# Reordered first stages of a diffusion step: parameter loads, state-space tables and modulation chunks

**Profiler page.** One profiled execution on the slowest core, in us unless ns is written; L12 is line 12 of the kernel. 1 busy time (PEld: TensorE's weight loads), 2 busy tenths in 40 slices (PEclk: granted clock), 3 DMA queues, 4 the chain that ended last, 5 costly groups with the idle time before them and its releaser, 6 DMA issues.

```text
span 980.1 us, 14592 instructions
## 1 busy us (share of the span) xinstructions
PE 900.1 (92%) x5804; PEld 489.0 (50%) x5804; DVE 420.2 (43%) x1094; ACT 193.8 (20%) x414; POOL 7.4 (1%) x7
## 2 busy tenths in 40 slices
PE   3896998999998999999999999999989989989974
PEld 0565785455566655447635346336336335336432
DVE  4549999993012133337423343232232232232236
ACT  3133252010122200133211111201211211211202
POOL 0000000000000000000000000000000000000002
PEclk9988999899999899999999999999999999999997
DMA  9930112766051930300899999999999999999991
GB/s 320 347 124 1 44 44 94 288 244 235 1 207 36 396 115 1 128 29 37 358 420 411 426 426 426 426 426 427 427 425 427 425 426 426 427 426 419 391 400 67
DMA packets 53354, 272.54 MB, mean 278 GB/s; under 512 B 5730, under 2 KB 18440, under 8 KB 24992
## 3 DMA queue, kind: packets, MB, share of 16 engines
q1 hardware_dynamic: 52002, 268.10, 67.7%
q10 hardware_dynamic: 1280, 3.47, 1.0%
HBM read 268.30 MB, written 3.24 MB: 277 GB/s over the span
## 4 chain that ended last, share of the span: by engine, by line
PE 54%; DMA 8%; ACT 2%; issue 2%; DVE 2%; SPq 1%; DVEq 0%
PE bank L1615 16%; PE bank L1654 8%; PE bank L1591 7%; PE bank L1636 6%; DMA sb<-w 4%; PE bank L1482 4%; DMA sb_W<-w 3%; PE bank L1468 3%; PE bank L1451 2%; PE bank L1505 2%; PE bank L1539 1%; PE bank L1472 1%; DVE sb L2000 1%; SPq L1171 1%; PE bank L1499 1%
## 5 line engine op out<-in xcount | busy, mean ns | idle before, releaser
L1615 PE MATMUL bank<-sb 128*32 128x512 f32 (+2 forms) x1312 | 190.1, 610 | 13.8 <-DMA sb<-w 8.3
L1615 PEld LDWEIGHTS bank<-sb 128*32 128x32 f32 (+2 forms) x1312 | 55.9, 116 | 113.7 <-issue 112.7
L1636 PE MATMUL bank<-sb 128*32 128x512 f32 (+2 forms) x552 | 87.4, 596 | 4.7 <-ACT sb L1758 4.7
L1591 PE MATMUL bank<-sb_Y,sb_ST 128*128 128x512 f32 x312 | 83.3, 415 | 5.4 <-DVE sb L2187 2.3
L752 PE MATMUL bank<-early 128*128 128x384 f32 x256 | 87.1, 501 | 1.0 <-DMA early<-w_in 1.0
L2000 DVE TENSOR_TENSOR sb<-sb,bank 128x512 f32<-128x512 f32 x78 | 53.7, 688 | 62.5 <-PE bank L1591 61.3
L1654 PE MATMUL bank<-sb_S,sb_H 128*128 128x512 f32 (+1 forms) x336 | 74.4, 380 | 0.9 <-DVE sb L2000 0.9
L1591 PEld LDWEIGHTS bank<-sb_Y,sb_ST 128*128 128x128 f32 x312 | 54.7, 191 | 39.7 <-DVE sb L2000 13.9
L752 PEld LDWEIGHTS bank<-early 128*128 128x128 f32 x256 | 49.4, 195 | 41.1 <-issue 7.4
L1654 PEld LDWEIGHTS bank<-sb_S,sb_H 128*128 128x128 f32 x336 | 59.3, 188 | 18.2 <-issue 6.0
L2104 DVE TENSOR_TENSOR sb_Y<-bank,sb_Y 128x512 fp32r<-128x512 f32 x52 | 36.0, 692 | 67.8 <-ACT sb_Y L1763 67.8
(11 more groups left out here) (295 smaller groups left out, 1057.0 us busy)
## 6 DMA issues: line engine op xcount, KB each, us to landing
sb<-w SPq DMA_DIRECT2D x161, 1024.0 KB, 16.9
sb_W<-w SPq DMA_DIRECT2D x31, 1024.0 KB, 20.6
early<-w_ada SPq DMA_DIRECT2D x21, 1024.0 KB, 9.3
early<-w_in SPq DMA_DIRECT2D x12, 1024.0 KB, 9.8
sb<-w_out SPq DMA_DIRECT2D x1, 4096.0 KB, 17.2
sb<-w_ada SPq DMA_DIRECT2D x3, 1024.0 KB, 26.1
sb<-ada_dram SPq DMA_DIRECT2D x6, 512.0 KB, 15.5
early<-w_proj_s SPq DMA_DIRECT2D x1, 2560.0 KB, 15.7
```

Of the source, the lines that this page charges most:

```text
L1591: ins = nc.tensor.matmul(bank[m % 2][:, :], ST[:, p, j * P:(j + 1) * P], YR[:, x, p % 2, 512 * h:512 * h + 512], start=p == ps[0] and x == ...
L1615: ins = nc.tensor.matmul(bank[2 + p % 2][c0:c0 + w, :], XT[:, c, P * p + c0:P * p + c0 + w], gate_up_weights(units)[:, :, c, :], start=c = ...
L1636: ins = nc.tensor.matmul(bank[y_bank[p][h]][c0:c0 + w, :], hidT[:, f, c0:c0 + w], down_weights(units)[:, f, 512 * h:512 * h + 512], start= ...
```

**Starting point.**

| | us |
|---|---|
| median of 3 runs (lowest, highest) | 981.86 (979.96, 981.91) |
| the profiled execution | 981.88 |
| its span | 980.1 |
| TensorE busy (PE) | 900.1 (92%) |
| VectorE busy (DVE) | 420.2 (43%) |
| ScalarE busy (ACT) | 193.8 (20%) |
| DMA | 272.54 MB, mean 278 GB/s |

**Task.**

```python
def adaln(cond, w_ada, b_ada):
    m = jax.nn.silu(cond) @ w_ada + b_ada           # (2 conditions) x 6*1024
    ...
def trunk_layer(x, cond, h0_r, h0_i, p):
    sh1, sc1, g1, sh2, sc2, g2 = adaln(cond, p["w_ada"], p["b_ada"])
    h = rms_norm(x, p["norm1_g"]) * (1.0 + sc1) + sh1
    proj = h @ p["w_in"]                            # 768 S5 inputs u, 256 Fourier inputs z, 2048 gates
    u_s5, u_f = proj[..., :D_S5], proj[..., D_S5:D_S5 + D_FNET]
    gl = jax.nn.sigmoid(proj[..., D_S5 + D_FNET:])
    y_s5, st_r, st_i = s5_branch(u_s5, h0_r, h0_i, ...)   # diagonal complex state space, 2 directions, 48 groups
    y_f = fourier_branch(u_f)
    merged = gl[..., 0, :] * (y_s5 @ w_proj_s5) + gl[..., 1, :] * (y_f @ w_proj_f)
    x = x + g1 * (merged @ p["w_out"])
    h = rms_norm(x, p["norm2_g"]) * (1.0 + sc2) + sh2
    x = x + g2 * moe(h, ...)                        # 64 experts, 6 for each token, and a shared one
```

**Patch.** The loads of `lam` and `log_dt` go first on SyncE's queue, the initial states and `d_skip` get a semaphore of their own (`s_more`), and ScalarE's queue issues `B` first and `C` after the tokens. TensorE turns all of `C` between the chunks of modulation block 0, before u, and issues two matmuls into bank 0, whose result is not used, after picking the modulation's columns. VectorE adds positions and normalizes between the first levels of `BP`, and does the first half of the last level of unit 0 before it waits for the modulation. ScalarE squares the tokens after the turned `B`. Blocks 1 and 2 of the modulation are made in pairs of chunks ahead of each pair of gates, and the ring's order follows that.

```diff
-        items += [("ada", 1, c) for c in range(6)] + [("gate", 0, 0), ("ada", 1, 6), ("ada", 1, 7)]
-        for n in range(1, 4):
-            items += [("gate", 0, n), ("ada", 2, 2 * n - 2), ("ada", 2, 2 * n - 1)]
-        items += [("gate", 0, 4), ("ada", 2, 6), ("gate", 0, 5), ("ada", 2, 7), ("gate", 0, 6), ("gate", 0, 7)]
+        late = [("ada", b, c) for b in (1, 2) for c in range(KC)]
+        for n in range(8):
+            items += late[2 * n:2 * n + 2] + [("gate", 0, n)]
...
# SyncE's queue
-                sp.dma_start(const, ...); cond[:, 0]; cond[:, 1]; LR; LI; LD; H0R; H0I; dsk_rows
+                LR; LI; LD (s_rows); cond[:, 0]; cond[:, 1]; const; H0R; H0I; dsk_rows (s_more)
                 load(0)
                 bias(0)
                 for n in range(1, len(items)):
                     load(n)
-                    if items[n] == ("in", 0, 0):
-                        for r, name in enumerate(("c_re", "c_im")):
-                            sp.dma_start(C_rows[r], ...).then_inc(s_c, 16)
...
# ScalarE
+                for r, name in enumerate(("b_re", "b_im")):
+                    act.dma_start(B_rows[r], ...).then_inc(s_b, 16)
                 x_tile(0)
                 ...
                 act.dma_start(at(o_H + D, D), i["k_pos"][P:2 * P, :]).then_inc(s_pos[1], 16)
+                for r, name in enumerate(("c_re", "c_im")):
+                    act.dma_start(C_rows[r], ...).then_inc(s_c, 16)
                 ...
-                for r, name in enumerate(("b_re", "b_im")):
-                    act.dma_start(B_rows[r], ...).then_inc(s_b, 16)
...
-                for j in range(NT):
-                    squares(j)
-                ... Sqrt
                 for k in range(4):
                     turned_rows(k)
+                for j in range(NT):
+                    squares(j)
+                ... Sqrt
+                for k in range(4, 8):
+                    turned_rows(k)
...
                 for m in range(16):
-                    if m == 2:
+                    if m == 6:
                         ada_rows(1)
-                    elif m == 12:
+                    elif m == 14:
                         ada_rows(2)
                     gate_cols(m)
...
# TensorE
                 ada(0, 0)
+                turns(0)
+                turns(1)
+                ada(0, 1)
                 ada_bias(0)
-                ada(0, 1)
+                turns(2)
+                turns(3)
                 param_rows()
                 ada(0, 2)
-                for k in range(4):
-                    turns(k)
                 ada(0, 3)
-                pe.wait_ge(ct_ok, 4)
+                turns(4)
+                turns(5)
+                ada(0, 4)
+                turns(6)
+                turns(7)
                 transposed(0)
-                ada(0, 4)
+                ada(0, 5)
+                pe.wait_ge(ct_ok, 8)
                 transposed(1)
-                ada(0, 5)
+                ada(0, 6)
                 transposed(2)
-                ada(0, 6)
                 ada(0, 7)
                 ...
                 ins.then_inc(s_mod, 1)
+                for n in range(2):
+                    nc.tensor.matmul(bank[0][:, :], ident, const[:, 0:512], start=True, stop=True)
...
                 u_chunk(0)
                 u_chunk(1)
-                for k in range(4):
-                    turns(4 + k)
-                    table(k)
+                table(0)
+                table(1)
                 by_chunk(0)
+                table(2)
+                table(3)
+                u_chunk(2)
                 table(4)
+                by_chunk(1)
                 table(5)
-                u_chunk(2)
-                by_chunk(1)
                 turned(0)
                 table(6)
+                by_chunk(2)
                 table(7)
-                by_chunk(2)
+                turned(1)
...
                 for j in range(NT):
                     z_rows(j)
-                    ada(1, j)
-                for c in range(NT, 6):
-                    ada(1, c)
-                gates(0)
-                gates(1)
-                ...
+                for n in range(8):
+                    ada(1 + n // 4, 2 * (n % 4))
+                    ada(1 + n // 4, 2 * (n % 4) + 1)
+                    if n % 4 == 3:
+                        ada_bias(1 + n // 4)
+                    gates(2 * n)
+                    gates(2 * n + 1)
...
# VectorE
-                with_position(0)
-                with_position(1)
-                with_position(2)
                 dve.wait_ge(row_T, 1)
                 ...
-                normed()
...
+                with_position(0)
+                with_position(1)
                 dve.wait_ge(ct_ok, 4)
-                for m in (0, 1, 2):
-                    bp_level(0, m)
+                bp_level(0, 0)
+                with_position(2)
+                bp_level(0, 1)
+                normed()
+                bp_level(0, 2)
+                bp_level(0, 4, slice(0, 1))
                 dve.wait_ge(s_mod, 1)
                 ...
-                bp_unit(0, (4,))
+                bp_level(0, 4, slice(1, 2))
+                bp_unit(0, ())
                 dve.wait_ge(ct_ok, 8)
```

More of the change, by code:

```diff
@@ L247, in build @@
         ring_in = [sem(f"ring_in{n}") for n in range(8)]
-        ring_used, s_bias = sem("ring_used"), sem("s_bias")
+        ring_used, s_bias, s_more = sem("ring_used"), sem("s_bias"), sem("s_more")
         s_const, s_cond, s_rows, s_c, s_b, s_dg = [sem(n) for n in ("s_const", "s_cond", "s_rows", "s_c", "s_b", "s_dg")]
@@ L356, in bias @@
                     elif b == 2:
-                        sp.wait_ge(gl_mm, 3)
+                        sp.wait_ge(gl_mm, 7)
                     sp.dma_start(bias_row, i["b_ada"][:, 2048 * b:2048 * (b + 1)]).then_inc(s_bias, 16)
-                sp.dma_start(const, i["k_const"]).then_inc(s_const, 16)
-                sp.dma_start(cond[:, 0], src_cond("c_ctx")).then_inc(s_cond, 16)
-                sp.dma_start(cond[:, 1], src_cond("c")).then_inc(s_cond, 16)
                 sp.dma_start(LR, i["lam_re"][0].rearrange("d (q a) n -> (d q) (a n)", a=2)).then_inc(s_rows, 16)
@@ L365, in _ @@
                 sp.dma_start(LD, i["log_dt"][0].rearrange("d (q a) -> (d q) a", a=2)).then_inc(s_rows, 16)
-                sp.dma_start(H0R, i["state_s5_re"][0, 0].rearrange("d (q a) n -> (d q) (a n)", a=2)).then_inc(s_rows, 16)
-                sp.dma_start(H0I, i["state_s5_im"][0, 0].rearrange("d (q a) n -> (d q) (a n)", a=2)).then_inc(s_rows, 16)
-                sp.dma_start(dsk_rows, i["d_skip"][0].rearrange("(f p) -> f p", p=P)).then_inc(s_rows, 16)
+                sp.dma_start(cond[:, 0], src_cond("c_ctx")).then_inc(s_cond, 16)
+                sp.dma_start(cond[:, 1], src_cond("c")).then_inc(s_cond, 16)
+                sp.dma_start(const, i["k_const"]).then_inc(s_const, 16)
+                sp.dma_start(H0R, i["state_s5_re"][0, 0].rearrange("d (q a) n -> (d q) (a n)", a=2)).then_inc(s_more, 16)
+                sp.dma_start(H0I, i["state_s5_im"][0, 0].rearrange("d (q a) n -> (d q) (a n)", a=2)).then_inc(s_more, 16)
+                sp.dma_start(dsk_rows, i["d_skip"][0].rearrange("(f p) -> f p", p=P)).then_inc(s_more, 16)
                 load(0)
@@ L372, in _ @@
                     load(n)
-                    if items[n] == ("in", 0, 0):
-                        for r, name in enumerate(("c_re", "c_im")):
-                            sp.dma_start(C_rows[r], i[name][0].rearrange("d g h n -> (d g) (h n)")).then_inc(s_c, 16)
-                    elif items[n][0] == "ada" and items[n][1] and items[n][2] == KC - 1:
+                    if items[n][0] == "ada" and items[n][1] and items[n][2] == KC - 1:
                         bias(items[n][1])
@@ L399, in squares @@
                     nc.scalar.activation(xsq, xbuf[j], ACT.Square, accum_out=nst[:, j:j + 1]).then_inc(nrm_sq, 1)
+                for r, name in enumerate(("b_re", "b_im")):
+                    act.dma_start(B_rows[r], i[name][0].rearrange("d g n h -> (d g) (n h)")).then_inc(s_b, 16)
                 x_tile(0)
@@ L405, in _ @@
                 act.dma_start(at(o_H + D, D), i["k_pos"][P:2 * P, :]).then_inc(s_pos[1], 16)
+                for r, name in enumerate(("c_re", "c_im")):
+                    act.dma_start(C_rows[r], i[name][0].rearrange("d g h n -> (d g) (h n)")).then_inc(s_c, 16)
                 act.dma_start(g1n, i["norm1_g"][0].rearrange("(p c) -> p c", c=KC)).then_inc(s_dg, 16)
                 act.dma_start(g2n, i["norm2_g"][0].rearrange("(p c) -> p c", c=KC)).then_inc(s_dg, 16)
-                for r, name in enumerate(("b_re", "b_im")):
-                    act.dma_start(B_rows[r], i[name][0].rearrange("d g n h -> (d g) (n h)")).then_inc(s_b, 16)
                 act.wait_ge(zero_ok, 1)
@@ L413, in _ @@
                     nc.scalar.activation(csil[:, :, r], cond[:, r], ACT.Silu).then_inc(s_csil, 1)
-                act.wait_ge(s_rows, 96)
+                act.wait_ge(s_rows, 48)
```

(50 more changed lines are left out.)

**After the run.** New time over old: 0.9889, so faster.

The changed kernel takes 970.49 us (median of four runs, 968.48 to 971.41) against 981.29 us: a ratio of 0.9889 with a 95% interval of 0.9869 to 0.9909, 10.8 us less. The profiled execution took 968.48 us, its span is 966.4 us.

What follows compares the result with a forecast made beforehand. TensorE's list was taken to bound the kernel from about 49 us to the projections, with the experts starting behind it. Turning C early (12 us) plus pairing chunks (10 us) gave 22 us less: 960 us, range 951 to 969 us.

Steps and rivals of the forecast that it cites:

- u begins 4 us later: Ahead of the modulation: turning C and TensorE's wait for ScalarE delay u by 4 us, leaving 12 of 16 us.
- all gained ahead of the experts reaches the end: Experts start when TensorE's list is through, so the 12 + 10 = 22 us gained ahead should reach the end.
- Chunks in a row outrun their loads: Modulation chunks between gates: pairs leave each load over 10 us, removing waits and slower matmuls, 10 us in all.
- The feared case: Ring of five slots: loads of about 20 us, seven pairs waiting 5 us each, end near 992 us; slower: 0.04.
- the late last chunk: The modulation's last chunk, made late by the pairing, may cost 0 to 1 us.
- VectorE waits for C; turn it early: From u to the lag kernels: next table unit starts 12 us earlier, lag kernels about 16 us earlier if u stays.
- the two extra matmuls: In the gap ahead of u: they fill it, so the first 32 u matmuls gain up to 3 us.
- ScalarE copies turned C only behind the square root: Ahead of the modulation: TensorE waits for these copies; counted with turning C in u's 4 us delay.
- the turning of C: Some 4.5 us leaves the stretch behind u and moves ahead of the modulation, part of u's 4 us delay.
- u 0 to 8 us later: The front, ahead of u: its delay of 0 to 8 us was said to decide the forecast's range.

**Where the prediction was right and where it failed.**

The main cause of the gain is the spreading of the modulation chunks between the gates: alone, on the kernel before, it took 971.56 us against 981.73 us, 10.2 us less, almost the 10.8 us of the whole change. The rest of the change, the reordered front, gained 2.3 us alone. The forecast was 960 us, 22 us less. Two of its steps failed, that u begins 4 us later and that all gained ahead of the experts reaches the end; either error alone would have left the time within the stated range of 951 to 969 us.

- **Chunks in a row outrun their loads: 10 us.** Right. From the first z matmul to the end of the gates the stretch fell from 122.2 to 111.4 us, 10.7 us; the waits for loads of 6.1 us and the slower matmuls behind them are gone, and when the old order of chunks alone was put back, waits of 6.2 us returned. The feared case, loads of 20 us that make each pair wait, did not come: the gates have no idle time before them. (The prediction put that case near 992 us; its own figures, seven waits of 5 us on top of 960, make 995.) Nor did the late last chunk cost anything there: from the end of the gates to the first product of the projections it is 41.7 us, before and after.
- **VectorE waits for C; turn it early: 16 us from u to the lag kernels, with u where it was.** Right: that stretch fell from 43.5 to 25.8 us, 17.8 us. VectorE's second table unit begins right behind the first, the wait of 8.08 us is gone, and with the two extra matmuls the first 32 u matmuls take 10.5 instead of 13.4 us. Their net worth is about 1 us, not 3: without them the first 32 u matmuls took 12.8 us, but from the matmuls that pick the modulation's columns to the lag kernels it was 32.1 us, against 30.9 to 31.3 us in five traces with them.
- **u 4 us later.** This step failed: u began 11.9 us later, at 60.81 instead of 48.87 us, so the lag kernels came 5.8 us earlier and not 12. The first modulation chunk was usable 4.5 us later, a term that the prediction put at nothing without looking at the order of the loads. With C's load put behind four chunks the first product came 1.8 us earlier, so C is part of it; what makes the rest was not tried (B's two loads, now first on ScalarE's queue, are the nearest candidate).

  Next, ScalarE copies turned C only behind the square root: the prediction named this wait but took it and the turning together as part of 4 us. It did not see that the root itself had moved: VectorE now begins the tokens behind its wait for the turned parameter rows, 11.0 us long, where it had done them before that wait. So TensorE stood 4.22 us, and the matmuls behind the wait ran slower, 3.65 us for a group that took 2.07 us without it.

  With the tokens' work put ahead of VectorE's wait, u began 36.1 instead of 42.1 us behind the first product and the kernel took 961.28 us; with only two of ScalarE's copies put ahead of the root, 37.4 us and 966.69 us. So of the 11.9 us, 4.5 are the late first chunk, 6.0 the late tokens' work, and 1.4 are left, which stand mostly at the two extra matmuls. With the tokens' work ahead, the turning of C, which the prediction charged, cost nothing in sum: from the first product to the picking of the modulation's columns it was 30.5 us, and 30.6 before, where waits of 3.9 us for loads stood in it. So the failing term is shown, and it is 8 us too small, which alone would have put the time at 968 us. The prediction allowed for u 0 to 8 us later, which by its own sum is 956 to 964 us; the range it stated was wider than that.
- **What is gained ahead of the experts reaches the end.** This step failed too, by 5.7 us. In the profiled pair 16.5 us were gained at the end of the gates, 15.5 us where the expert weights begin, and 13.7 us at the end of the span; the median shows 10.8 us. The first 1.0 us goes with the projections, where the granted clock stood at 0.50 for 10.2 us instead of 6.8. From the first expert weights on it took 514.1 instead of 512.3 us. In the changed kernel TensorE's granted clock averaged 0.80 and 0.77 in two stretches of 8 us, some 44 to 60 us behind the issue of these weights, and the stream of weights then ran at 255 GB/s for 8 us, 3.2 us of transfer lost. With the tokens' work put ahead of VectorE's wait the clock stayed at 1.00 there, the rate fell only to 379 GB/s, this part took 512.3 us, and all that was gained reached the end (20.6 us at the issue of the weights, 20.5 in the median). That slower TensorE frees the slots later fits these rows but was not tried alone, a low clock 318 us behind the issue in that kernel (0.57 over 8 us) was followed by no drop, and why the clock falls in some executions and not in others is open. The rest of the difference between the profiled execution (968.48 us) and the median (970.49 us) is in runs without a trace here.

The Trainium skill, "ScalarE: Activation LUTs", section "What ACT_TABLE_LOAD costs", gives about 1283 ns for a table load and about 1380 ns for a drain beside it. The trace agrees on the load, 1.28 us ahead of the square root, but shows no such drain: the load begins 0.02 us behind the instruction before it, and the root 0.01 us behind the load's end. The load is not what makes the root late: it ran while ScalarE still waited for VectorE, whose last input to the root ended at 42.50 us, and the root began at 42.80 us.

**What to carry to other kernels.**

When work is moved ahead of a stage, follow every engine's own list through that stage: what an in-order engine has to wait for now holds up all that stands behind the wait in its list, and here moving the tokens' work behind such a wait made u 6.0 us later, more than the late loads did (4.5 us). Loads that feed short products from a small ring (1 MB for about 1 us of chunk products) should alternate with products that work long on one load (10.6 us on each 1 MB of gate weights); this was worth 10 us with no other change. Time won ahead of a stage bound by its transfers is worth what the start of its transfers moves, less what that stage loses itself, and that differed by up to 3 us between the executions profiled here (512.0 to 515.1 us).

**What the runs showed of the hardware.**

- In the kernel before eight `w_ada` matmuls took 1.94 us from 14.3 to 36.5 us and 1.07 us from 38.0 us on. The trace has no record of the granted clock ahead of 37.6 us, and the 1.00 that the windows show there stands for a missing record, not for a measured clock.
- With two matmuls in a gap of TensorE of 1.94 us the granted clock was 1.00 through u: the first 32 u matmuls took 10.5 to 10.6 us in the five traces with the two, and 12.8 to 13.5 us in the three without. The two themselves took 1.98 us where the granted clock was 1.00, but 3.41 us where it was 0.50 (57.5 to 60.4 us of the kernel after).
- In a stage bound by DMA, 6.8 us at a granted clock of 0.50 were followed some 12 us later by a dip of the transfer rate to 255 GB/s for 8 us, and this part of the kernel was 1.8 us longer (514.1 against 512.3 us). Three of the eight traces show this at the same place; that the one causes the other was not tried.
